# A second pair of PSUM banks for the attention scores of the mixers

### What does this kernel compute?

```python
def window_attention(q, k, v, kc, vc, sink):
    ...
    s_band = jnp.einsum('bnqkgd,bnjkd->bnkgqj', qb, kw).astype(jnp.float32) * scale
    ...
    s_ctx = jnp.einsum('bnqkgd,blkd->bnkgql', qb, kc).astype(jnp.float32) * scale
    ...
    p = jax.nn.softmax(jnp.concatenate([s_sink, s_ctx, s_band], axis=-1), axis=-1)
    ...
def sq_relu_mlp(h, w1, w2):
    return jnp.square(jax.nn.relu(h @ w1)) @ w2
...
for l in range(DEPTH):
    hx = modulate(rms_norm(x, norm1_g[l]), sh1, sc1)
    if l % 2 == 0:
        out_x, out_c = even_mixer(hx, hc, ...)   # projections, pooling, window_attention, output projection
    else:
        out_x = conformer_conv(hx, *conv_args)
    x = x + g1 * out_x
    x = x + g2 * sq_relu_mlp(modulate(rms_norm(x, norm2_g[l]), sh2, sc2), mlp_w1[l], mlp_w2[l])
```

### What was edited?

A score unit may take banks 2 and 3 as well, when both are free and banks 0 and 1 are not both free. Every other unit, in every layer, takes banks 2 and 3 only when no other bank that it may use is free. The exponential reads the pair that its score unit was given. As `Plan` chooses by what is free, the order of units on all engines is made anew.

```diff
+SECOND_PAIR = [2, 3]
...
+        def free_pairs():
+            return [pair for pair in ([0, 1], SECOND_PAIR) if pair[0] in free_banks and pair[1] in free_banks]
...
                         if k == "sc":
-                            if not (0 in free_banks and 1 in free_banks):
+                            if not free_pairs():
                                 continue
                         elif n > len(usable()):
                             continue
...
                     if k == "sc":
-                        got = [0, 1]
+                        got = free_pairs()[0]
                         scores[u[1]] -= 1
                     else:
-                        got = sorted(usable(), key=lambda b: free_banks[b][1])[:n]
+                        got = sorted(usable(), key=lambda b: (b in SECOND_PAIR, free_banks[b][1]))[:n]
...
-                    e.activation(PP[i % NPP][:, :, :], PSP[0][:, :, :], AF.Exp, scale=0.125).then_inc(act["sc"], 1)
+                    e.activation(PP[i % NPP][:, :, :], PSP[PLAN.bank[u][0] // 2][:, :, :], AF.Exp, scale=0.125).then_inc(act["sc"], 1)
```

### What does the profiler show before the change?

One profiled execution on the slowest core, in us unless ns is written; L12 is line 12 of the kernel. 1 busy time (PEld: TensorE's weight loads), 2 busy tenths in 40 slices (PEclk: granted clock), 3 DMA queues, 4 the chain that ended last, 5 costly groups with the idle time before them and its releaser, 6 DMA issues.

```text
span 3089.9 us, 43506 instructions; the slowest of 8 cores (3070.8 to 3089.9 us)
## 1 busy us (share of the span) xinstructions
PE 2941.8 (95%) x17932; PEld 1377.2 (45%) x17932; DVE 2018.5 (65%) x2992; ACT 1190.8 (39%) x1902; POOL 435.2 (14%) x394
## 2 busy tenths in 40 slices
PE   3899999999999989999999989999999999999997
PEld 2443555545544444555544433444444434444443
DVE  1755866666756768666669656656667557766568
ACT  3757511111554655111127566211126546411114
POOL 1312200000311303000014012100004011200003
PEclk9999999999999999999999999999999999999998
DMA  9590357311235754753312110576132485133112
GB/s 176 113 140 4 55 82 108 58 28 29 55 77 117 107 122 75 116 82 48 52 31 35 31 25 6 83 118 94 28 55 40 120 150 100 14 55 55 28 28 109
DMA packets 210918, 220.22 MB, mean 71 GB/s; under 512 B 13088, under 2 KB 183584, under 8 KB 210720
## 3 DMA queue, kind: packets, MB, share of 16 engines
q0 software_dynamic: 143136, 147.97, 32.3%
q1 hardware_dynamic: 67584, 69.47, 8.5%
HBM read 347.96 MB, written 17.40 MB: 118 GB/s over the span
## 4 chain that ended last, share of the span: by engine, by line
PE 83%; DVE 8%; DMA 5%; ACT 3%; SPq 1%; issue 1%; POOL 0%; DVEq 0%; POOLq 0%; ACTq 0%
PE ps L818 83%; DVE yb L824 2%; DVE TMP L827 2%; DVE X L827 2%; DMA g<-gscratch 1%; DMA wr<-w_mod 1%; DMA wr<-w_in 1%; ACT P L821 1%; DMA gscratch<-gst 1%; DVE outb L827 1%; DVE hid L824 1%; SPq L1784 1%; DMA ros<-ropes 1%; ACT H L821 1%; DMA X<-xT 0%
## 5 line engine op out<-in xcount | busy, mean ns | idle before, releaser
L818 PE MATMUL ps<-H,wr 128*128 128x512 bf16 (+1 forms) x6624 | 1406.0, 368 | 4.4 <-DVE H L824 2.5
L827 DVE SCALAR_TENSOR_TENSOR X<-ps,MODV,X 128x512 f32<-128x512 f32 (+1 forms) x1296 | 903.8, 718 | 165.2 <-PE ps L818 100.8
L818 PE MATMUL ps<-hid,wr 128*128 128x512 bf16 (+1 forms) x4608 | 977.7, 369 | 19.3 <-DVE hid L824 14.8
L818 PEld LDWEIGHTS ps<-H,wr 128*128 128x128 bf16 x6624 | 640.0, 98 | 719.5 <-issue 33.3
L821 ACT ACTIVATE RB<-ps 128x512 f32<-128x512 f32 (+1 forms) x648 | 370.1, 572 | 1364.0 <-PE ps L818 1323.1
L824 DVE TENSOR_TENSOR hid<-RB 128x512 bf16<-128x512 f32 (+1 forms) x576 | 402.4, 702 | 521.2 <-ACT RB L821 520.6
L818 PEld LDWEIGHTS ps<-hid,wr 128*128 128x128 bf16 x4608 | 447.3, 98 | 510.9 <-issue 15.2
L1725 POOL TENSOR_TENSOR HF<-HF 128x512 f32<-128x512 f32 (+1 forms) x152 | 196.8, 1295 | 482.7 <-ACT HF L821 469.0
L827 DVE SCALAR_TENSOR_TENSOR TMP<-X,AB,RST 128x512 f32<-128x512 f32 (+1 forms) x296 | 233.9, 821 | 33.5 <-ACT RST L821 17.1
L821 ACT ACTIVATE H<-TMP,AB 128x512 bf16<-128x512 f32 (+1 forms) x296 | 195.4, 687 | 68.6 <-DVE TMP L827 68.2
L821 ACT ACTIVATE HF<-X 128x512 f32<-128x512 f32 (+1 forms) x304 | 174.2, 601 | 102.2 <-DVE X L827 64.2
(11 more groups left out here) (81 smaller groups left out, 1400.6 us busy)
## 6 DMA issues: line engine op xcount, KB each, us to landing
wr<-w POOLq DMA_DIRECT2D x64, 1024.0 KB, 10.2
wr<-w_mod POOLq DMA_DIRECT2D x48, 1024.0 KB, 9.7
g<-gscratch SPq DMA_DIRECT2D x256, 135.0 KB, 3.1
wh<-pw POOLq DMA_DIRECT2D x22, 512.0 KB, 6.3
X<-xT SPq DMA_DIRECT2D x4, 2048.0 KB, 11.4
wr<-pw POOLq DMA_DIRECT2D x8, 1024.0 KB, 8.3
gscratch<-gst SPq DMA_DIRECT2D x64, 128.0 KB, 1.9
outT<-outb SPq DMA_DIRECT2D x16, 512.0 KB, 2.9
```

The lines of the kernel that those rows point to most:

```text
L818: return self.carry(self.engine.matmul(*args, **kw))
L827: return self.carry(self.engine.scalar_tensor_tensor(*args, **kw))
```

### How fast was the old version?

| what | before |
|---|---|
| time, median of 3 runs | 3090.45 us (3087.83 to 3092.25) |
| profiled execution, its time | 3091.43 us |
| span of its slowest core (3070.8 to 3089.9 over the cores) | 3089.9 us |
| TensorE busy | 2941.8 us, 95% |
| VectorE busy | 2018.5 us, 65% |
| ScalarE busy | 1190.8 us, 39% |
| share of TensorE in the chain that ended last | 83% |

### Did it help?

Change in run time: -0.23%.

The changed kernel takes 3086.31 us (median of 20 executions) where the kernel before took 3092.4 us (median of 20 beside them). The ratio is 0.9977, with a 95% interval of 0.9966 to 0.9987: 0.23% faster, about 7 us.

A forecast was written before the change was run, and what follows sets the result against it. TensorE was taken to bound the kernel where the change acts; 3090 - 7 (waits for exponentials) - 3 (clock returning) + 3 (other waits) gave about 3083 us, 8 times in 10 between 3064 and 3104.

The forecast's parts named there:

- the likeliest of the three: Whole kernel: faster by over 0.2%, chance 0.44; within 0.2%, 0.29; slower by over 0.2%, 0.27.
- Waits for exponentials, 7 us off: Mixers: the change removes most of TensorE's 9.6 us of waits for exponentials, 5.8 of them in layer 2; 7 us saved.
- Clock that may return, 3 us: Where TensorE idles less, some clock lost in windows at 0.90 and 0.93 of full speed may return; 3 us saved.
- Other waits take 3 us back: Projections lose two banks to scores and the order is replanned, so other waits, as for rotated queries, grow; 3 us added.
- A pair is not the rate limit otherwise: Score steps: one pair allows a cycle below 2 us, while 78 steps come one every 2.8 us.
- Six banks in turn are enough for the MLP: MLP: TensorE is busy 50.00 of 50 us, VectorE 29.6, and six banks in turn were expected to be enough.
- The strongest way to a slower end: Four banks left, late evictions, shorter MLP bank rotation: 0.1 us on each of 160 steps adds 16 us, giving 3106 us.

### Why was the prediction right, and where its sum was not?

The predicted 3083 us lay 3 us from the measured 3086.31 us, and faster was the likeliest of the three; the measured gain of 0.23% has an interval of 0.13 to 0.34%, which leaves open whether it is over 0.2%. That the sum met the time is in good part luck: it had waits shrink by 7 and grow by 3 us, and they grew by 6.4 us, while a gain of 10.2 us that it did not have made up for that. The main cause of the outcome: layer 2 became 13.0 us shorter and layer 0 became 6.8 us longer. Both figures are means over two and more traces of each order of units (layer 2: 700.3 and 699.6 us before, 686.8 and 687.1 us after; layer 0: 920.2 and 921.8 us before, 924.7 to 929.9 us in four traces after). The sum, 6.2 us, is the measured 7 us within its interval. The parts of it, from the same means (half clock is the loss in stretches where TensorE was granted 0.50 of its clock):

| us | layer 0 | layer 2 | both |
|---|---|---|---|
| waits of TensorE | +8.6 | -2.2 | +6.4 |
| lost to half clock | +4.0 | -6.5 | -2.5 |
| the rest: fewer changes between kinds of units | -5.9 | -4.3 | -10.2 |

- *Waits for exponentials, 7 us off.* This step failed. Over the whole span they grew from 9.6 to 12.6 us; by layers, as means over the cores, they fell from 6.8 to 4.3 us in layer 2 and rose from 3.1 to 7.4 us in layer 0. The prediction counted a wait as gone when the bank it waited for was no longer the only one. But scores in twos finish layer 0's attention 44 us earlier, take the projections from between them, and end in a stretch where TensorE has nothing else to do while ScalarE makes one exponential per 1.02 us. When scores were kept from following one another, the waits of layer 0 fell from 35.1 to 29.2 us.
- *Clock that may return, 3 us.* Right in size as a sum (2.5 us), but by luck: in layer 2 6.5 us came back and in layer 0 4.0 us more were lost. Of the 6.5 us, 5.0 are of the attention; the other 1.5 are a fall of the clock near the end of the layer's MLP that the kernel after does not have, for a cause that no run shows. In the kernel before, TensorE ran dry twice in layer 2's attention, busy for 6.23 and 5.73 of 10 us, and a stretch at 0.50 of the clock (1.2 of 2.4 GHz) followed each time on every core. The Trainium skill (TensorE: Matmul & The Clock Gate, section A second HAM failure mode: psum-queue depth-cycling) tells of a kernel whose many small idle gaps between groups of matmuls made the clock fall and rise again; the trace agrees, with gaps of 0.61, 0.61, 1.52 and 1.01 us ahead of the first of these falls. The clock went with the order of units more than with the pair itself: with one pair in layer 2, the order of before lost 5.8 to 8.1 us in three traces, each with both falls on all eight cores, and another order, with one dry place instead of two, lost 2.0 us; with two pairs the orders lost 1.1 to 4.7 us. Why the clock fell behind that one dry place on two cores (6.40 of 10 us busy on a core where it did not) is not settled.
- *Other waits take 3 us back.* Right in kind, too small. All waits together, exponentials among them, grew by 6.4 us; in layer 0 those for rotated queries and keys are part of it (6.4 us instead of 4.2, as means over the cores), as the key, query and pooling projections end 15 to 18 us later.
- *A pair is not the rate limit otherwise*, so the sum had no other gain. This is where 10.2 us were overlooked. A unit behind one of its own kind is cheaper: a score behind a score 0.22 us, behind anything else 0.32, because its weight load, 0.1 us, then runs under the matmuls before it. Attention that is done sooner leaves the large units to follow one another. Such neighbours rose by 60 in layer 0 and 64 in layer 2, and 10.2 us over 124 is 0.08 us for each. When no score was planned directly behind a score, this came back (4.5 us in layer 0, 5.0 in layer 2) as time that is neither wait nor clock. One of the six orders of layer 2 lies off this by 2 us (layer 2 with 438 such neighbours, 676.9 us), so the price is an average.
- *Six banks in turn are enough for the MLP.* Its window after is as full as before, 50.00 of 50 us. With only the rule that other units take banks 2 and 3 last, and one pair for scores, the kernel was 6 us slower (ratio 1.0020), but that stands in layer 0's mixer, whose order it also changes; and without that rule the second pair gave the whole gain too (0.9975).
- *The strongest way to a slower end* named four banks and late evictions. Of the five variants that kept that rule in one or both layers and gave the second pair to one layer or to none, none was clearly faster; two were slower, by 0.20 and 0.22%, and a third took 3106 and 3108 us. All three have longer layers 0 (926.9 to 929.9 us against 920.2); no run showed the MLP's shorter rotation as the cost.

### What carries over to other kernels?

A wait named in the profile is not a term that can be struck: when the work around it is ordered anew it goes to where the engine next runs dry, so ask which work is left there. In a static order that keeps one engine full, count the changes between kinds of units and the dry places in front of a fall of the clock beside the waits; here they moved 10 us and 5 us where the wait in layer 2 moved 2.5. One change that acts in two layers can gain in one and lose in the other: measure each half of it.

### What did the runs show of the hardware?

- A unit of two score matmuls costs TensorE 0.22 us behind a unit of its own kind and 0.32 us behind another, by the medians of when the units end, a `pv` unit 0.43 and 0.55 us. In the traces before and after, where no wait stands between two units, the unit's first weight load (0.1 us) starts 0.21 us ahead of its matmul behind a unit of its own kind; from a score to a `pv` unit, from either to a large unit or back, it starts 0.002 to 0.004 us ahead, and the load is no longer hidden. The shape in which the array is used decides, not the kind: a pooling unit (128*128) behind a large unit (128*128) has its load 0.21 us ahead too. The Trainium skill (TensorE: Matmul & The Clock Gate, section The mechanism) says that a weight load is pulled ahead of running matmuls where its row groups do not conflict with theirs, or where it goes to the background weight buffer. The traces show loads pulled ahead inside large units too, which use the same rows throughout; why a change of shape ends that, no run here isolates.
- Whether the clock fell went with the order of units: the order of before had two stretches at 0.50 in the attention of layer 2 on every core in three traces, and another order with one pair of banks, which differs at 267 of 674 places, lost 2.0 us instead of 5.8 to 8.1.
- The same order of units on other cores gave 0.9977 and 0.9987, with intervals that overlap.
